# States of the sample tokens in an mLSTM step: smaller products, steps half a unit apart

**Profile.** The page is one execution under the profiler, slowest core; times in us unless marked ns, Lnnn a source line. Parts: engine busy times, 40 slices in busy tenths (PEclk is TensorE's granted clock), DMA queues, the critical chain, the costliest instruction groups (busy, mean ns, idle before and its releaser), DMA issues.

```text
span 794.7 us, 14395 instructions
## 1 busy us (share of the span) xinstructions
PE 709.3 (89%) x5450; PEld 567.7 (71%) x5450; DVE 393.2 (49%) x870; ACT 294.5 (37%) x530; POOL 140.9 (18%) x247
## 2 busy tenths in 40 slices
PE   1999999999999999999799999985999999687880
PEld 1799999999666689999688899874565554343430
DVE  3575433466755553848677577647622222111123
ACT  5433554375633354656433445434211111101010
POOL 6000100000443400042342110000112322121110
PEclk9999999999999999999999999996999999999995
DMA  5243443321888934372898659937899999999975
GB/s 202 107 149 118 149 156 122 131 103 72 283 245 252 273 131 166 107 244 100 267 351 291 213 190 383 374 110 267 345 421 420 419 419 421 418 419 421 420 311 208
DMA packets 38185, 202.57 MB, mean 255 GB/s; under 512 B 7442, under 2 KB 7970, under 8 KB 18914
## 3 DMA queue, kind: packets, MB, share of 16 engines
q1 hardware_dynamic: 23938, 158.98, 51.8%
q0 software_dynamic: 13744, 41.32, 16.4%
q10 hardware_dynamic: 432, 1.31, 0.4%
HBM read 184.24 MB, written 23.12 MB: 261 GB/s over the span
## 4 chain that ended last, share of the span: by engine, by line
PE 63%; DMA 18%; DVE 11%; ACT 4%; issue 3%; SPq 0%; POOL 0%; DVEq 0%; ACTq 0%; POOLq 0%
PE bank L1871 23%; DMA fm<-in_w_moe 11%; PE bank L1875 10%; PE bank L2243 7%; PE bank L1861 4%; DMA em<-in_w_moe 4%; PE bank L2263 3%; PE bank L2033 2%; DVE rm L1201 2%; ACT rm L860 1%; PE bank L2215 1%; DMA out_C_sample<-fm 1%; DMA fm<-y_rows 1%; PE bank L2127 1%; PE bank L2022 1%
## 5 line engine op out<-in xcount | busy, mean ns | idle before, releaser
L1871 PE MATMUL bank<-rm 128*128 128x320 f32 x1344 | 205.7, 311 | 0.0
L1871 PEld LDWEIGHTS bank<-rm 128*128 128x128 f32 x1344 | 197.4, 188 | 4.4 <-issue 3.9
L1201 DVE TENSOR_TENSOR rm<-fm,rm 128x2048 fp32r<-128x2048 f32 x48 | 110.2, 2295 | 64.9 <-ACT rm L860 64.3
L1875 PE MATMUL bank<-rm 128*128 128x256 f32 x960 | 122.2, 286 | 0.0
L1875 PEld LDWEIGHTS bank<-rm 128*128 128x128 f32 x960 | 118.5, 194 | 1.2 <-DVE fm L1600 0.5
L2243 PE MATMUL bank<-fm,em 128*64 128x256 f32 x368 | 90.9, 392 | 16.6 <-DMA fm<-in_w_moe 11.3
L860 ACT ACTIVATE rm<-fm 128x2048 fp32r<-128x2048 f32 x48 | 92.1, 1919 | 16.5 <-PE bank L1871 10.2
L2243 PEld LDWEIGHTS bank<-fm,em 128*64 128x64 f32 x368 | 48.5, 139 | 51.7 <-issue 29.6
L2245 PE MATMUL bank<-fm,em 128*64 128x256 f32 x320 | 79.7, 394 | 0.0
L1159 ACT ACTIVATE fm<-bank 64x256 f32<-64x256 f32 x32 | 12.0, 375 | 137.7 <-PE bank L2245 137.7
L792 POOL DMA_INDIRECT y_rows<-fm,im x32 | 28.9, 903 | 166.7 <-DVE fm L1767 166.7
(11 more groups left out here) (411 smaller groups left out, 942.0 us busy)
## 6 DMA issues: line engine op xcount, KB each, us to landing
fm<-in_w_moe SPq DMA_DIRECT2D x57, 1024.0 KB
fm<-in_w_dense SPq DMA_DIRECT2D x48, 1024.0 KB, 4.9
em<-in_w_moe SPq DMA_DIRECT2D x39, 1024.0 KB
fm<-in_state_C POOLq DMA_DIRECT2D x32, 257.0 KB, 5.7
out_C_sample<-fm POOLq DMA_DIRECT2D x32, 257.0 KB, 7.0
fm<-in_cache_kT POOLq DMA_DIRECT2D x16, 512.0 KB, 7.1
fm<-in_cache_v POOLq DMA_DIRECT2D x8, 512.0 KB, 5.1
em<-in_cache_v POOLq DMA_DIRECT2D x8, 512.0 KB, 7.5
```

Source lines behind the costliest of these rows:

```text
L1201: s(TT(pair[c % 2][1], cube(raw[c % RAW1], KC), pair[c % 2][0], ALU.subtract), sem("split_done"))
L1871: ins = mm(bank[b][:, 0:NT], w[:, k, P * u:P * (u + 1)], a[:, k, :], start=first, stop=final)
L1875: ins = mm(bank[b][0:r, 0:CW], a[:, k, TILE0[u]:TILE0[u] + r], w[:, k, :], start=first, stop=final)
```

**Old kernel.**

| what | value |
|---|---|
| median of three runs | 799.26 us |
| span of the profiled execution | 794.7 us |
| TensorE (PE) busy | 709.3 us, 89% |
| VectorE (DVE), ScalarE (ACT) busy | 393.2 us, 294.5 us |
| first and last query by a state on TensorE, start | 201.6 us, 282.9 us |
| waits of DVE for L2033 (key by value), 198 to 286 us | 25.4 us in 22 |
| PE weight loads of L2033 idle until ACT L1012 (masked keys), 198 to 286 us | 10.4 us in 20 |
| issues of state loads (POOL) idle until DVE L1440 (step done), 198 to 286 us | 44.7 us in 28 |

**Computes.**

```python
def mlstm_chunk(carry, xs):
    C, n, m = carry                      # samples: L = 8 tokens, C is state_C
    q, k, v, ig, lf = xs
    ...
    s = jnp.einsum('bhtd,bhsd->bhts', q, k) * w_intra
    num = w_inter[..., None] * jnp.einsum('bhtd,bhde->bhte', q, C) + jnp.einsum('bhts,bhse->bhte', s, v)
    den = w_inter * jnp.einsum('bhtd,bhd->bht', q, n) + jnp.sum(s, axis=-1)
    h = num / jnp.maximum(jnp.abs(den), jnp.exp(-m_t))[..., None]
    ...
    w_rows = jnp.exp(b[..., -1:] - b + ig - m_new[..., None])
    C_new = decay_state[..., None, None] * C + jnp.einsum('bhs,bhsd,bhse->bhde', w_rows, k, v)
    n_new = decay_state[..., None] * n + jnp.einsum('bhs,bhsd->bhd', w_rows, k)
    return (C_new, n_new, m_new), h
```

**Change tried.** Stage SB is replaced by several. SP (ScalarE, VectorE) splits a head's weighted keys and its values into a high part on 64 rows and the remainder on 64 others; SC spreads them with four products by a 0/1 matrix (`pick`), so that each sample has its own 32 rows of high and low parts. SK, the step, is then two products of 32 rows by 258 columns in the single-pass type, and the VectorE update. SQ takes the queries of two samples at once in four column tiles of 32, so it waits for two states. SE finishes the head. Steps are put half a unit apart (`mid` is a list of stages in the middle of a unit), from the end of ga through fk's third chunk; F1, F3 and F2 of the sample tile move from fk's first two chunks to its fourth, and N1 and N2 of fk two units later. The order of samples changes accordingly. ScalarE no longer masks keys, the fourth state is loaded earlier, and two small row loads move from SyncE's queue to ScalarE's. The list of stages after which the weight split comes late (`LATE`) names SK in place of SB.

```diff
-LATE = ("SB", "FP3", "FS1", "P1", "P2", "N2")
+LATE = ("SK", "FP3", "FS1", "P1", "P2", "N2")
...
     after("ga", 1, 0).append(("F2", 0, 0))
 
-    after("ga", 2, 1).append(("SA", 0, 0))
-    after("ga", 3, 0).append(("F1", 1, 0))
     for h in range(HM):
-        for b in range(BS):
-            line = after("ga", 3, 1, (h * BS + b) * 9 // (HM * BS))
-            line.append(("SB", h, b))
-            if h == 0 and b in (4, 5, 6):
-                line.extend({4: (("F2H", 1, 0),), 5: (("F2L", 1, 0), ("F2H", 1, 1)), 6: (("F2L", 1, 1),)}[b])
-        if h < HM - 1:
-            line.append(("SA", h + 1, 0))
+        after("mv", h, 1).append(("SA", h, 0))
+    after("ga", 2, 1).append(("SP", 0, 0))
+    after("ga", 3, 0).extend((("F1", 1, 0), ("SC", 0, 0)))
     after("ga", 3, 1).append(("F3", 1, 0))
-    after("fk", 0, 0).append(("F1", 2, 0))
-    after("fk", 0, 1).append(("F3", 2, 0))
-    after("fk", 1, 0).append(("F2", 2, 0))
+    slots = [after("ga", 3, 1)]
+    for section, chunk in [("gb", c) for c in range(CPS)] + [("fk", c) for c in range(3)]:
+        for u in range(units_of(CPS * SECTIONS.index(section) + chunk)):
+            if u < 2:
+                slots.append(mid[CPS * SECTIONS.index(section) + chunk, u])
+            slots.append(after(section, chunk, u))
+    for n, line in enumerate(slots):
+        h, q = n // BS, n % BS
+        if q % 2 == 0:
+            line.append(("SQ", h, q // 2))
+        line.append(("SK", h, sample_of(n)))
+        if h == 0 and q in (3, 4, 5):
+            line.extend({3: (("F2H", 1, 0),), 4: (("F2L", 1, 0), ("F2H", 1, 1)), 5: (("F2L", 1, 1),)}[q])
+        if h < HM - 1 and q == 4:
+            line.append(("SP", h + 1, 0))
+        if h < HM - 1 and q == 6:
+            line.append(("SC", h + 1, 0))
+        if q == BS - 1:
+            line.append(("SE", h, 0))
+    assert len(slots) == HM * BS
+    after("fk", 3, 0).append(("F1", 2, 0))
+    after("fk", 3, 1).append(("F3", 2, 0))
+    after("fk", 3, 2).append(("F2", 2, 0))
 
     for w, section in enumerate(("fk", "fq")):
         for t in range(3):
-            after(section, 3, 2, 2 * t).append(("N1", w, t))
-            after(section, 3, 2, (4, 5, 8)[t]).append(("N2", w, t))
+            late = 2 * (1 - w)
+            after(section, 3, 2, 2 * t + late).append(("N1", w, t))
+            after(section, 3, 2, (4, 5, 8)[t] + late).append(("N2", w, t))
 
     after("fv", 2, 1).extend((("FS0", 0, 0), ("FR", 0, 0)))
...
+
+    return n % BS // 2 + BS // 2 * (n % 2)
+
+
+def place_of(b):
+
+    return b % 4 // 2, 2 * (b % 2) + b // 4
 
 
...
+        at = kT_end - 2 * DE - 2 * DM - 2
+        assert at >= base_gb + KC * NT + 3 * D
         Cin.append(cube(fm[:, at:at + 2 * DE], 2))
-        assert at + 2 * DE <= base_gb + 2 * D + 2 * HM * DE
+        at += 2 * DE
+        assert base_gb + KC * NT + 4 == ROWS_AT
+        k_parts, v_parts = sr[:, at - ROWS_AT:at - ROWS_AT + DM], sr[:, at - ROWS_AT + DM:at - ROWS_AT + 2 * DM]
+
+        DV = DM + 2
+        k_rows, v_rows = [], []
+        for at in (0, base_x - ROWS_AT, base_x - ROWS_AT + 2 * DM + 2 * DV, base_x - ROWS_AT):
+            k_rows.append(cube(sr[:, at:at + 2 * DM], 2))
+            v_rows.append(cube(sr[:, at + 2 * DM:at + 2 * DM + 2 * DV], 2))
+        assert KC * NT + 4 + 2 * DM + 2 * DV <= 2 * D + 2 * HM * DE and 4 * (DM + DV) <= 2 * HM * DE
 
         Cout = [cube(take(2 * DE), 2) for _ in range(2)]
         W = take(3 * HM * P).rearrange("p (t h s) -> p t h s", t=3, h=HM)
...
             g(nc.gpsimd.memset(vx2[0:q, :, DM:DE], 1.0))
             nc.gpsimd.memset(mprev[:, 0, :], 0.0).then_inc(sem("consts"), 1)
+
+            const(lows, 1.0)
+            tri(lows, 4, 0, 0.0, [[-32, 4]], 1, -TS)
+            tri(lows, 4, 0, 0.0, [[32, 4]], -1, 2 * TS - 1)
+            const(pick, 0.0)
+            for m, i, upper in ((0, 0, 2), (1, 1, 2), (2, 0, 1), (3, 1, 1)):
+                to = pick[:, m, :].rearrange("p (a c g q) -> p g a c q", a=2, c=2, g=4)
+                for g3 in range(3):
+                    tri(to[:, g3], 0, 0, 1.0, [[-TS, 2], [-TS * BS // 2, 2], [-1, TS]], 1,
+                        -2 * TS * i - (NS if g3 == upper else 0), op=ALU.not_equal)
+            nc.gpsimd.memset(small[:, 95:96], 0.0).then_inc(sem("consts"), 1)
 
             def pe_past(st):
 
...
@@ -713,19 +763,20 @@
 
             def state(n):
 
-                pool.dma_start(Cin[n % NCIN], A["state_C"][n % BS, n // BS]).then_inc(sem(f"cin_in{n % NCIN}"), 16)
+                pool.dma_start(Cin[n % NCIN], A["state_C"][sample_of(n), n // BS]).then_inc(sem(f"cin_in{n % NCIN}"), 16)
 
             for n in range(NCIN - 1):
                 state(n)
+            pe_past(("P1", 1, HM - 1))
+            state(NCIN - 1)
             pool.wait_ge(sem("cx_done"), 2 * HM)
-            state(NCIN - 1)
             out(O["C_prompt"], Cx, "stored")
             for n in range(HM * BS):
 
                 pool.wait_ge(sem("cout_full"), n + 1)
                 if n + NCIN < HM * BS:
...
@@ -865,12 +916,10 @@
                 n0, n = units(c)
                 if sec == "fk" and cc == 0 and u == 0:
 
+                    pe_past(("SK", 0, BS - 1))
+                if sec == "fq" and cc == 0 and u == 0:
+
                     act.wait_ge(sem("cout_full"), HM * BS)
-                if sec == "fq" and cc == 0 and u == 0:
-
-                    act.wait_ge(sem("stored"), 16 * 5)
-                    for i in range(NCOUT):
-                        act.wait_ge(sem(f"cout_out{i}"), 16 * (HM * BS // NCOUT))
                 b = (n0 + i) % NRING
                 if u == 2:
 
...
@@ -986,6 +1032,11 @@
                 r = ROWS[t]
                 for i in range(2):
                     gate_hi(t, i)
+                if t == 2:
+
+                    act.wait_ge(sem("hv_full"), 6)
+                    act.dma_start(gk, A["k_norm_g"].partition_broadcast(P)).then_inc(sem("rows_in"), 16)
+                    act.dma_start(gq, A["q_norm_g"].partition_broadcast(P)).then_inc(sem("rows_in"), 16)
 
             def gate_hi(t, i):
                 r = ROWS[t]
...
@@ -995,31 +1046,25 @@
             def F2H(st):
                 gate_hi(st[1], st[2])
 
-            def SA(st):
+            def SP(st):
                 h = st[1]
-                n = 2 * HM + h
-                pe_past(("P2", 1, HM - 2 + h) if h < 2 else ("SB", h - 2, BS - 1))
+                pe_past(("P1", 1, HM - 1) if h == 0 else ("SC", h - 1, 0))
                 act.wait_ge(sem("low_added"), n_low(first("mv") + h + 1))
-                s(A_(vx2[NS:2 * NS, h, :], vx2[0:NS, h, :], ACT.Copy))
-                for k in range(2):
-                    s(A_(kw[n % 2][NS * k:NS * (k + 1), 0:P], kM(2, h)[:, P * k:P * (k + 1)], ACT.Copy,
-                         scale=ew[0:NS, 2, 8 + h:9 + h]), sem("kw_ready") if k else None)
-                keys_of_step(h * BS)
-
-            def keys_of_step(n):
-                if n >= 2:
-                    pe_past(("SB", (n - 2) // BS, (n - 2) % BS))
-                s(A_(kwm[n % 2][:, 0:P], kw[n // BS % 2][:, 0:P], ACT.Copy, scale=blk8[:, n % BS:n % BS + 1]),
-                  sem("kwm_ready"))
-
-            def SB(st):
-                _, h, b = st
-                if b < BS - 1:
-                    keys_of_step(h * BS + b + 1)
-                else:
-                    got(st, 5)
-                    act.wait_ge(sem("inter_used"), HM + h)
-                    s(A_(inter[0:NS, :], bank[5][NS:2 * NS, 0:DE], ACT.Copy), sem("inter_upper"))
+                s(A_(k_parts[0:NS, :], kM(2, h), ACT.Copy, scale=ew[0:NS, 2, 8 + h:9 + h]))
+                s(A_(v_parts[0:NS, :], vx(2, h, DM), ACT.Copy), sem("kw_ready"))
+
+            def SC(st):
+                h = st[1]
+                got(st, 3)
+                if h == 1:
+                    act.wait_ge(sem("stored"), 16 * 5)
+                done(A_(k_rows[h], cube(bank[3][:, 0:2 * DM], 2), ACT.Copy), 3)
+
+            def SE(st):
+                h = st[1]
+                got(st, 5)
+                act.wait_ge(sem("inter_used"), HM + h)
+                s(A_(inter[0:NS, :], bank[5][NS:2 * NS, 0:DE], ACT.Copy), sem("inter_upper"))
 
             def N1(st):
                 _, w, t = st
@@ -1037,6 +1082,10 @@
             def N2(st):
                 _, w, t = st
                 r = ROWS[t]
+                if w == t == 0:
+
+                    for i in range(NCOUT):
+                        act.wait_ge(sem(f"cout_out{i}"), 16 * (HM * BS // NCOUT))
                 for i, b in enumerate((6, 7)):
                     got(st, b)
                     ins = A_((fkT, fqT)[w][:, 4 * i:4 * i + 4, TILE0[t]:TILE0[t] + r],
...
@@ -1408,42 +1460,62 @@
             def SA(st):
                 h = st[1]
                 got(st, 3)
-                n = 2 * HM + h
-                pe_past(("P2", 1, HM - 2 + h) if h < 2 else ("SB", h - 2, BS - 1))
-                done(TT(SW[n % 2][0:NS, 0:64], bank[3][0:NS, 0:64], W[2][0:NS, h, 0:64], ALU.mult), 3)
                 if h == 0:
```

(178 more changed lines are left out.)

**After the run.** Slower: a run takes 2.4% more time than it did.

The kernel after the change takes 815.48 us, the median of four runs (812.88 to 819.67), against 798.35 us for the kernel before, also the median of four runs: a ratio of 1.0242, 95% interval 1.0201 to 1.0284. It is slower by 17 us by the medians, by 19 by the ratio, where 20 us of gain were forecast. The profiled execution took 815.72 us and spans 814.3 us.

A forecast was written before the change was run, and what follows sets the result against it. The prediction took TensorE as the limit, transfers close behind, and the state buffers' round to pace the changed stretch: 87 us for 107, so 20 us gained and 779 us in all, range 768 to 792.

The forecast's parts named there:

- TensorE is the limit, the transfers close behind: From 200 to 242 us TensorE is busy 40.80 of 42.00 us, the DMA engines 0.90 busy at 274 GB/s.
- 0.73 us of TensorE's time saved a step: Smaller query and key by value products save 0.73 us a step, 23 us over 32 steps; spreading products add about 2.
- about 80: Steps and first three fk chunks on TensorE alone: 107 us shrinks to 86, about 80 without idle gaps.
- Four steps take 11 to 12 us for the round of the buffers: In the steps' stretch, half a unit, update, split, issue and a 5.7 us landing; stretch taken as 87 us for 107.
- the forecast's own 88 to 93: Whole stretch of the steps at the buffers' round of 11 to 12 us per four steps, where nothing softens it.
- The attention's first query keeps its distance from the end of the steps: Behind the steps, the queries of attention keep their distance, so the 20 us gained stay.
- The way to the other side: Landings stay at 9.0 us under denser traffic: some 14 us per four steps, 112 us stretch, 804 us; slower 0.07.

The follow-up runs named there:

- both edits together: Kernel after the change with six state buffers instead of four and VectorE's mid-unit update ahead of the weight split: 793.19 us against 794.75 for the kernel before, ratio 0.9967.

**Why the prediction was wrong.**

The change removed work from TensorE where, once it was removed, TensorE no longer set the pace. The main cause of the 17 us: the four buffers for the samples' states come round too late for a query that wants two states at once, with the update that releases a buffer (and the banks of the next key by value products) held behind a weight split on VectorE. TensorE's idle time rose by 17.9 us (85.4 to 103.3), and the gaps brought the lower clock (where an edit took the waits away or shortened them, it was 1.00 again), at which the same dense products took 15.9 us longer (370.7 to 386.6); the 18 us that the steps' products saved (48.1 to 29.8, before the 3.5 us of the products that spread the parts) were more than paid away by these two. With two more buffers alone the kernel took 799.26 us, with the update put ahead of the split alone 798.13, with the query of one state at a time alone 803.40, where the kernel before took 795.13; and with every query issued twice it took 814.36 against 815.48 without, in part because the clock rose with the added work (mean 0.956 to 0.964 against 0.949 to 0.954): the wait, not the work, is the limit.

Point by point:

- **TensorE is the limit, the transfers close behind.** So the trace of before shows it (busy for 40.80 of 42.00 us), and that was rightly read; it was a statement on the old load. The transfers' rate was not the limit of the kernel after: their busy share was 0.61 from 203 to 243 us and 0.86 from 243 to 283 us, and six buffers ended the waits for states with the share at 0.93 in the later window.
- **0.73 us of TensorE's time saved a step (one sample's state for one head).** It was 0.50: a step costs 0.72 us (0.57/2 for the query, 0.43 for the two products of 32 rows), not 0.49, against 1.22 before. So the work of the stretch with the steps at the full clock is 86.0 us, measured with the update put ahead of the split, and not about 80. The query was taken from rows of four column tiles and came near (0.57 for two steps, not 0.49). The product was priced at 0.12 us from rows of dense products in a long run and took 0.21.
- **Four steps take 11 to 12 us for the round of the buffers, so the stretch with the samples' steps takes 87 us instead of 107.** This is the step that failed. The mechanism was named, a query of two states that wants the later buffer sooner, but mis-sized: the stretch took 116.7 us (203.4 to 320.1), 14.6 us per four steps. It is made up of 86.0 us of work, 12.2 us that the same work took longer at the lower clock (98.2 − 86.0) and 18.5 us in which TensorE idled (3.8 in the kernel before). The 87 us also lay below the forecast's own 88 to 93 for that round, with no reason given, and eight times 11 to 12 us is 88 to 96. The estimate counted VectorE's split once, took the landing at its median and the half unit at its full-clock 1.86 us. In the trace the update waits for ScalarE's part and the split (1.93 and 2.30 us), the load that counts takes 6 to 9 us from its issue (6.03, 7.17, 7.51 and 9.25 on the chain), and the half unit of 12 dense products takes 3.1 to 3.6 us when the clock is down. The Trainium skill, in "TensorE: Matmul & The Clock Gate", section "Architectural detail: the array is 16× 32×32, not 1× 128×128", calls VectorE's queue strictly first in, first out; the trace agrees, since the update stood behind a split that it had no need of, and changing that order alone brought back 16 us.
- **The clock was left out.** The sum had no term for it: the granted clock, 1.00 before, was 0.87 from 203 to 243 us and from 243 to 283 us, which cost 12.2 us in the stretch. That the smaller products lower it is ruled out, as it was 1.00 with the same products where the update came ahead of the split.
- **The attention's first query keeps its distance from the end of the steps.** It did not: it was 81.5 us before and 89.9 after. The stages put behind fk's fourth chunk stand on the path there, and about 7 of the 8.4 us come with them: in every other run that kept them there, with the waits in the stretch or without, the distance was 88.3 to 88.8 us. With the steps and these stages at the old places the stretch from fk to that query took the old 106 us. The last 1 to 2 us are peculiar to the kernel after, whose first 48 dense products there took 7.22 us where 6.02 was usual, at the lower clock.
- **The way to the other side: state loads that stay at 9 us from issue to landing, and 804 us in all.** The time came out past that, and only in part by this way. The median landing fell from 5.7 to 4.8 us, and the load was issued late; but the four landings that a query waited for took 6.03 to 9.25 us. By an estimate from these rows, some 7 of the 11.9 us that TensorE waited there would have gone had each landed in 5.7 us. Why these four were long was not tried.

With both edits together, 793.19 us, the change is worth 0.3% (0.9967), not the 2.5% forecast; some 7 us of what the stretch gained are lost again at the moved stages ahead of the attention, and what the wait for one of the four output buffers takes stays open.

**What to carry to other kernels.**

Before TensorE work is priced as a gain, follow one buffer through its whole round, in the order in which each engine's queue really holds the instructions: here one weight split ahead of an update of 0.96 us was worth 16 us. Taking two buffers at once for the sake of overlap on TensorE takes one out of a ring of four; here the kernel was 11 us faster when it took one at a time. With six buffers the two were not compared. A gap on TensorE may cost twice, once as idle time and once more in the work behind it, so look at the granted clock of each stretch and compare the same group of products in both traces.

**What the runs showed of the hardware that was not expected.**

The same mean busy time went with either clock of TensorE. From 243 to 283 us TensorE was busy for 34.67 of 40 us at a granted clock of 0.87 in the kernel after, and for 35.07 at 1.00 with the update ahead of the split; it did 212 products in the one and 254 in the other. Nor does a single gap tell: two gaps of much the same length, the first in the kernel after and the second with the update ahead of the split, each stood behind five or more half units (12 dense products each) of 2.0 us, and the 12 products behind them took 3.10 us in the one and 1.93 in the other (TensorE in order of time; the last figures are idle time and what ended it):

```profile
245.90 2.03 PE L1946 MATMUL bank<-rm 128*128 128x320 f32 x12
249.51 0.64 PE L2111 MATMUL bank<-fm 128*32 128x257 f32 x8 [1.58 <-DMA fm<-in_state_C]
...
250.52 3.10 PE L1946 MATMUL bank<-rm 128*128 128x320 f32 x12
```

```profile
245.89 2.02 PE L1952 MATMUL bank<-rm 128*128 128x320 f32 x12
249.31 0.64 PE L2117 MATMUL bank<-fm 128*32 128x257 f32 x8 [1.40 <-DMA fm<-in_state_C]
...
250.90 1.93 PE L1952 MATMUL bank<-rm 128*128 128x320 f32 x12
```

What makes the clock fall behind the one and not behind the other these runs do not settle. A product of 32 rows was dearer than one of 128: 0.43 us for two of 258 columns, where dense single-pass products of 256 columns and 128 rows come every 0.12 us in a long run. Part of that may come with the short group and not with the 32 rows: four products of 128 rows and 256 columns on their own (those that spread the parts) took 0.68 us at the full clock in the kernel after, 0.17 us each. No run took the two apart.
